# Gated DeltaNet phase: where the next head's projection pieces stand between the join products

### What does this kernel compute?

```python
proj = h @ w_in
qkv_c = silu(causal_dwconv(proj[..., :GDN_QKV]))          # q, k, v; z and the gates come from proj as well
kk = einsum('cbhik,cbhjk->cbhij', kc, kc)
A = where(strict, bc[..., :, None] * kk * gamma, 0.0)
Tm = triangular_solve(eye + A, eye, lower=True, unit_diagonal=True)
u, w = Tm @ (vc * bc), Tm @ (kc * bc * exp(decay))
def step(S, xs):                                           # from chunk to chunk
    v_new = u_c - w_c @ S
    o = qd_c @ S + attn_c @ v_new
    S = S * dl_c + kt_c.T @ v_new
o = rmsnorm(o) * silu(z);  y = o @ w_out
```

### Which lines change?

The numbers of pieces per batch stay the same. At levels 3 to 6 no piece stands at "B" any more; batch 0 has two at "A" there, batches 1 and 2 have 1, 1, 2, 2, and two more at "A" of level 2 (4 in place of 2). In batches 1 and 2 the chain's steps 3 to 8 each come one place later.

```diff
         if r == BATCHES:
             return {"A": 1, "B": 1, "T": 7}[place] if l < 4 else 0
-        return {"P": (8, 5, 5)[r], "A": (4, 3, 2, 1, 1, 1, 1)[l], "B": (1, 2, 1, 1, 1, 1, 1)[l]}[place]
+        return {"P": (8, 5, 5)[r], "A": ((4, 3, 2, 2, 2, 2, 2) if r == 0 else (4, 3, 4, 1, 1, 2, 2))[l],
+                "B": (1, 2, 1, 0, 0, 0, 0)[l]}[place]
 
 
     def steps(r, l, place):
@@ -824,7 +825,7 @@
             return ()
         if r == BATCHES:
             return tuple(s for s in (2 * l + "AB".index(place),) if s < 9)
-        return {0: (0, 1), 1: (2, None), 2: (3, 4), 3: (5, 6), 4: (7, 8)}.get(l, (None, None))["AB".index(place):][:1]
+        return {0: (0, 1), 1: (2, None), 2: (None, 3), 3: (4, 5), 4: (6, 7), 5: (8, None)}.get(l, (None, None))["AB".index(place):][:1]
```

### What did one profiled run look like?

One profiled execution on the slowest core, in us unless ns is written; L12 is line 12 of the kernel. 1 busy time (PEld: TensorE's weight loads), 2 busy tenths in 40 slices (PEclk: granted clock), 3 DMA queues, 4 the chain that ended last, 5 costly groups with the idle time before them and its releaser, 6 DMA issues. The chain is left out here.

```text
span 3327.4 us, 54213 instructions
## 1 busy us (share of the span) xinstructions
PE 3108.8 (93%) x19666; PEld 2993.5 (90%) x19666; DVE 1504.1 (45%) x3265; ACT 838.5 (25%) x1775; POOL 1170.8 (35%) x1005
## 2 busy tenths in 40 slices
PE   5999999999879999999999799999789999999998
PEld 4888888888768999999999699999689999999997
DVE  4466667666652533333333433433424333333334
ACT  2333444334432200111001224444512011110112
POOL 3323323323243534444343141312335344443430
PEclk7999999999979999999999899999899999999999
DMA  3101100010011111111110110101212111111101
GB/s 130 29 9 27 28 21 21 13 28 21 16 59 47 57 45 44 50 44 46 42 47 28 53 46 21 39 21 33 73 45 62 41 50 44 45 50 38 50 25 52
DMA packets 202972, 136.66 MB, mean 41 GB/s; under 512 B 32280, under 2 KB 192848, under 8 KB 202640
## 3 DMA queue, kind: packets, MB, share of 16 engines
q1 hardware_dynamic: 202896, 135.63, 13.8%
HBM read 120.98 MB, written 14.63 MB: 41 GB/s over the span
## 5 line engine op out<-in xcount | busy, mean ns | idle before, releaser
L92 PE MATMUL ps<-act_hi,w_hi 128*128 128x352 f32 x2328 | 798.5, 343 | 39.9 <-POOL w_lo L1643 20.9
L94 PE MATMUL ps<-act_hi,w_lo 128*128 128x352 f32 x2328 | 754.1, 324 | 0.0
L93 PE MATMUL ps<-act_lo,w_hi 128*128 128x352 f32 x2328 | 752.8, 323 | 0.0
L92 PEld LDWEIGHTS ps<-act_hi,w_hi 128*128 128x128 f32 x2328 | 442.7, 190 | 45.8 <-POOL w_lo L1643 21.5
L93 PEld LDWEIGHTS ps<-act_lo,w_hi 128*128 128x128 f32 x2328 | 443.8, 191 | 2.5
L94 PEld LDWEIGHTS ps<-act_hi,w_lo 128*128 128x128 f32 x2328 | 441.3, 190 | 0.0
L154 POOL TENSOR_TENSOR ffn_hi<-w_stage,one 128x512 fp32r<-128x512 f32 x200 | 209.6, 1048 | 658.3 <-PE ps L94 619.3
L92 PE MATMUL ps<-act_hi,ffn_hi 128*128 128x352 f32 x1344 | 435.4, 324 | 0.6 <-POOL ffn_lo L156 0.6
L93 PE MATMUL ps<-act_lo,ffn_hi 128*128 128x352 f32 x1344 | 431.6, 321 | 0.0
L94 PE MATMUL ps<-act_hi,ffn_lo 128*128 128x352 f32 x1344 | 431.5, 321 | 0.0
L154 POOL TENSOR_TENSOR w_hi<-w_stage,one 128x512 fp32r<-128x512 f32 x192 | 203.7, 1061 | 641.3 <-PE ps L94 337.6
(11 more groups left out here) (316 smaller groups left out, 4761.7 us busy)
## 6 DMA issues: line engine op xcount, KB each, us to landing
w_stage<-in_ffn_w_gu SPq DMA_DIRECT2D x88, 512.0 KB, 3.7
w_stage<-in_ffn_w_down SPq DMA_DIRECT2D x44, 512.0 KB, 3.5
w_stage<-in_gdn_w_in SPq DMA_DIRECT2D x32, 512.0 KB, 4.1
x_kept<-x SPq DMA_DIRECT2D x2, 4224.0 KB, 12.7
x<-x_kept SPq DMA_DIRECT2D x16, 528.0 KB, 3.8
load_rows<-in_x_prompt SPq DMA_DIRECT2D x8, 512.0 KB, 4.4
w_stage<-in_gdn_w_out SPq DMA_DIRECT2D x8, 512.0 KB, 3.9
w_stage<-in_ml_w_in SPq DMA_DIRECT2D x16, 256.0 KB, 4.6
```

What stands on the lines that cost most here:

```text
L92: pe.matmul(out, w_hi, rhs_hi, start=first, stop=False)
L93: pe.matmul(out, w_hi, rhs_lo, start=False, stop=False)
L94: return pe.matmul(out, w_lo, rhs_hi, start=False, stop=last)
```

### How fast was the old version?

| | |
|---|---|
| median of 3 runs | 3327.88 us (3320.14 to 3329.3) |
| profiled execution | 3329.51 us, span 3327.4 us |
| granted TensorE clock, mean | 0.968 |
| TensorE matmul busy | 3108.8 us (93%) |
| TensorE weight load busy | 2993.5 us (90%) |
| VectorE busy | 1504.1 us (45%) |
| ScalarE busy | 838.5 us (25%) |
| GpSimd busy | 1170.8 us (35%) |
| DMA, mean | 41 GB/s |

### What was predicted before the run?

TensorE was taken to set the time where the change acts. Gains of 7, 11 and 14 us less 7 and 4 us made 21 us off 3327.9: 3307 us, 8 in 10 between 3292 and 3323.

### What happened to the run time?

About level: a run takes 0.39% less time than it did.

The kernel with the change takes 3313.53 us (median of 7 runs, 3309.76 to 3319.52) against 3327.88 us before, measured beside it. The ratio is 0.9961, with a 95% interval of 0.9947 to 0.9975: faster by 14.4 us, inside the forecast range, and two thirds of the forecast gain of 21 us.

What follows compares the result with a forecast made beforehand.

Steps and rivals of the forecast that it cites:

- only gaps and switches can go: Heads carrying projection pieces: all 96 pieces and all products stay, so the change can remove only TensorE's gaps and switches.
- Fewer runs of pieces: Four runs fewer in each of three batches, seven heads: 84 switches of 0.08 us, 7 us gone.
- The wait for the state: Chain step 3's 2.15 us wait: two more pieces come before it, transposes wait instead; 0.8 us per 14 batches, 11 us gone.
- The wait for the copied product: Joins with one piece behind the first product: a second piece covers the 0.25 us wait at 56 joins, 14 us gone.
- New waits: Some 35 joins without piece or chain step wait 0.2 us for VectorE's first subtraction: 7 us added; convolution taps 4 more.

### Why was the prediction right in its number and wrong in its main term?

The main cause of the 14.4 us is TensorE's clock. In the kernel before, TensorE stood still for 2.15 us at level 2 of batch 1 in six of the seven heads that carry pieces (1.75 us in the first), waiting for the chain's state, and then ran a few products at the lower clock (granted clock 0.54 over 3.7 us). The change puts two more pieces ahead of that place; the wait is then 1.72 us, and in its trace no piece of the seven heads ran at the lower clock. With nothing moved, and only eight matmuls that nothing reads put into that wait (and into the same one of batch 2), the kernel before went from 3326.99 to 3317.55 us, and six of its heads from 656.17 to 648.68 us: 7.5 of the 11.3 us that the change takes off them (to 644.89 us). The other 4 us are what batch 0 gives, where two pieces stand behind the first product of a join: batch 0 filled so, with the eight unread matmuls in the later batches, made the six heads 644.67 us and the kernel 3312.62 us. In batch 0 the waits for the copy of the first product shrink by 8.8 us in six heads; 1.9 us of new waits in it and 2.9 us in the next batch take part of that back.

Point by point, with waits counted from start to start beyond the usual step (0.16 us behind a matmul of a piece, 0.11 us behind a product of 128 columns, rows at the lower clock left out) and over the seven heads:

- **That with all products kept "only gaps and switches can go" was the step that failed.** The forecast priced every product at the durations of the full clock and had no term for the clock, though in the trace of the kernel before the product behind the 2.15 us wait shows 0.69 us and others of its kind 0.38 us. The granted clock of these stretches is 1.00 and, with its edges, 0.54: TensorE's two levels, 2.4 and 1.2 GHz. The Trainium skill, "TensorE: Matmul & The Clock Gate", section "Part 1: The HAM clock gate", states the same two levels, and that the gate follows how busy the engine has been of late on a schedule of its own that no kernel restarts. The trace agrees so far as one kernel (a single piece moved ahead of the wait), with the same 1.67 us wait in six heads, fell to the lower level in three of them.
- **Fewer runs of pieces, forecast at 7 us: nothing.** There are 77 runs fewer, not 84, as the level-6 piece of a head's last batch already ran on into the pieces behind it. And a switch to a piece costs no time. Its first matmul holds the queue 0.25 us in place of 0.16, but the last product ahead of it gives way as much sooner: six products take 0.68 us up to another product and 0.58 us up to a piece, so the two together are 0.83 us with the switch and 0.84 us without. The forecast read the first matmul's row without the row ahead of it. In the kernel before:

```profile
517.54 0.83 PE L1112 MATMUL ps<-gdn_wz,gdn_z 128*128 128x128 f32 x6
518.22 0.83 PE L1115 MATMUL ps<-gdn_z,gdn_wz 128*128 128x128 f32 x6
518.80 0.41 PE L92 MATMUL ps<-act_hi,w_hi 128*128 128x352 f32 x1
519.05 0.32 PE L93 MATMUL ps<-act_lo,w_hi 128*128 128x352 f32 x1
```

- **The wait for the state, forecast at 11 us: the move was right, the size was not.** As forecast, the transposes wait for the spread of the solve in its place. Together the two waits cost 42.3 us before and 34.7 us after, 7.6 us less. The two pieces themselves did come for nothing: from the spread product to the transposes took 8.05 us before (505.19 to 513.24) and 8.08 us with two pieces more (497.01 to 505.09).
- **The wait for the copied product, forecast at 14 us: 17.3 us, about right.** It cost 19.84 us before and 2.56 us after. The 0.25 us that the forecast read in one row holds with little change at 49 of the 56 joins; at seven joins of batch 2 it was 0.7 us.
- **New waits, forecast at 7 and 4 us: 26.6 us.** Waiting for the first subtraction of the level before costs 18.7 us (1.2 before), for the spread product's input 10.4 us (4.5), for the chain's y 8.7 us (5.5); the forecast had no term for the last two. The largest single part stands at the last level of batch 2, where TensorE stood still for 1.05 to 1.09 us in five of the heads. VectorE is the reason: a convolution tap of the next head stands ahead of the subtraction, and without a piece behind the joins TensorE reaches the next level sooner. The product to be subtracted had ended at 547.03 (546.20 and 0.83 us), but the tap and the state's update hold VectorE till the subtraction starts at 548.11:

```profile
546.07 1.86 DVE L1433 TENSOR_SCALAR gdn_qkv<-gdn_raw,gdn_head_conv_w 128x1059 f32<-128x1059 f32 x1
548.11 0.54 DVE L1524 TENSOR_TENSOR gdn_z<-gdn_z,ps 128x384 f32<-128x384 f32 x1
```

```profile
548.80 0.91 PE L1086 MATMUL ps<-gdn_z,gdn_mt_level 128*128 128x128 f32 x6 [1.09 <-DVE gdn_z L1524]
```

- **The sum.** Of the forecast 21 us, switches were to give 7 and waits 14 (11 + 14 - 11). In the trace switches gave nothing, and all waits together cost 75.1 us where they had cost 73.3. In batches 1 and 2, apart from the clock, the moved pieces bring no gain: what two pieces gain in the long wait goes into the many small ones, as the whole change (644.89 us in six heads) is no faster than batch 0 filled as in it with the unread matmuls (644.67 us). That the time fell inside the range was luck: a cost that the forecast did not see, the clock's, stood in for gains that were not there.

Two readings of single runs would have misled. Batch 0 filled as in the change, alone, measured 3324.72 us against 3325.73, which looks as if it were worth nothing; its trace has batch 0 shorter by 7.0 us and the untouched batches longer by 7.1 us, 2.9 us of it a new wait for VectorE and the rest with 14 slow pieces in place of 8. And moving a single piece ahead of the wait gave 3316.09 us, most of the whole change, which looks like the worth of the wait; yet where the clock had not fallen, in batch 2, it gave 2.8 us in six heads.

### What carries over to other kernels?

When TensorE is over 90% busy and stands still once a round for about two microseconds, look at the durations of the products behind that wait, not only at its length: the same instruction at 0.49 in place of 0.32 us is the lower clock; here it cost 7.5 us in six heads, over half of the 12.9 us that TensorE stood still there. A few matmuls that nothing reads, put into the wait, tell the two costs apart. Independent work taken from places of 0.2 us and set into the long wait pays only while those places do not start to wait: one piece moved in batch 2 gave 2.8 us in six heads, while the whole change, which emptied all four places behind the joins, made that batch 3.0 us longer. And a matmul's row is read with the row ahead of it before a price is put on its place. Judge parts of a change by the stage's length and the granted clock in the trace, since a part's gain can be hidden by what the clock does behind it.

### What did the runs show of the hardware that was not expected?

- A stop of 1.67 to 2.2 us amid work at full speed was followed by half the clock in some heads and not in others, with the same instructions and the same wait: in batch 1 of the kernel before, in six heads behind 2.15 to 2.17 us and in the first behind 1.75 us; in its batch 2, in one head of seven behind 1.80 us; with one piece moved ahead, in three of six heads behind 1.67 us; behind 1.72 to 1.75 us in none of six in the change, and in two of six with batch 0 put back. The length of the wait alone does not decide it, and what else does was not settled here.
- How many pieces the lower level caught also varies: one in each head of the kernel before, one or two in a batch with batch 0 filled as in the change, and up to three behind the 2.3 to 2.7 us waits of the run with the two level-2 pieces put back behind the transposes.
- Unread work can make a kernel faster: 112 added matmuls took 9.4 us off.
- A switch from products of 128 columns to a matmul of 352 columns cost no time: in 281 such places of the kernel before at full clock, the last product and the first matmul together took 0.28 us from start to start, against 0.11 and 0.16 us without a switch.
